# An encoder layer on eight cores: the step of vb moved from the end of the projections to behind kb's

**Trace summary.** How to read it: one execution, slowest core, us unless ns; L and a number is a source line. 1 busy time by engine, 2 the same in 40 slices (tenths; PEclk the granted TensorE clock), 3 DMA queues, 4 the chain that set the end, 5 groups by cost and what they waited for, 6 DMA issues and landing times.

```text
span 428.4 us, 6551 instructions; the slowest of 8 cores (419.5 to 428.4 us)
## 1 busy us (share of the span) xinstructions
PE 374.0 (87%) x2445; PEld 347.4 (81%) x2445; DVE 281.6 (66%) x460; ACT 230.8 (54%) x434; POOL 206.1 (48%) x109
## 2 busy tenths in 40 slices
PE   6998999999878699999996988778778778789997
PEld 5776899999767598888895978768668668689997
DVE  2661414457787679885567687887888878884331
ACT  3744446566657579796454645354354354464440
POOL 4316224457444597514464544544544535565550
PEclk9899999999898969999996999999999999999999
DMA  7774226122206943516454446456456565469620
GB/s 171 214 216 175 82 95 179 58 99 98 99 0 181 256 127 90 159 38 220 133 151 138 147 148 182 151 159 172 148 173 166 147 178 163 140 193 297 226 74 20
DMA packets 22511, 62.79 MB, mean 147 GB/s; under 512 B 3040, under 2 KB 7632, under 8 KB 22480
## 3 DMA queue, kind: packets, MB, share of 16 engines
q1 hardware_dynamic: 22480, 62.38, 49.0%
HBM read 60.71 MB, written 0.84 MB: 144 GB/s over the span
## 4 chain that ended last, share of the span: by engine, by line
PE 39%; DVE 31%; ACT 14%; DMA 7%; issue 6%; SPq 2%; POOL 1%; ACTq 0%; DVEq 0%
DVE act_f L1019 12%; PE bank L1312 8%; ACT w_hi L548 7%; DVE w_lo L834 6%; PE bank L304 5%; PE bank L305 5%; PE bank L306 5%; PE bank L1313 4%; DMA w_raw<-panels 3%; PE bank L1192 2%; DVE x_hl L989 2%; DMA bias<-table_a 2%; DVE gate_in L1008 2%; DMA x_raw<-x_win 2%; DVE q L825 1%
## 5 line engine op out<-in xcount | busy, mean ns | idle before, releaser
L486 POOL TENSOR_TENSOR w_lo<-w_raw,w_hi 128x1024 fp32r<-128x1024 f32 x59 | 158.9, 2696 | 187.7 <-ACT w_hi L548 187.7
L1312 PE MATMUL bank<-x_hl,w_hi 128*128 128x412 f32 x352 | 111.1, 377 | 30.9 <-DVE w_lo L834 26.9
L548 ACT ACTIVATE w_hi<-w_raw 128x1024 fp32r<-128x1024 f32 (+1 forms) x92 | 95.9, 1047 | 27.0 <-PE bank L1313 22.6
L1312 PEld LDWEIGHTS bank<-x_hl,w_hi 128*128 128x128 f32 x352 | 67.2, 191 | 36.6 <-DVE w_lo L834 31.7
L1313 PE MATMUL bank<-x_hl,w_lo 128*128 128x206 f32 x352 | 91.7, 260 | 0.0
L1313 PEld LDWEIGHTS bank<-x_hl,w_lo 128*128 128x128 f32 x352 | 68.5, 195 | 0.0
L1312 PE MATMUL bank<-hidden_hl,w_hi 128*128 128x412 f32 x176 | 53.3, 368 | 2.7 <-DVE w_lo L834 1.5
L834 DVE TENSOR_TENSOR w_lo<-w_raw,w_hi 128x1024 fp32r<-128x1024 f32 (+1 forms) x33 | 43.1, 1307 | 16.8 <-ACT w_hi L548 16.8
L1019 DVE TENSOR_TENSOR act_f<-up_in,gate_act 128x206 f32<-128x206 f32 x22 | 54.0, 2454 | 0.2 <-issue 0.2
L304 PE MATMUL bank<-xh,w_hi 128*128 128x360 f32 (+2 forms) x160 | 50.3, 314 | 2.4 <-DVE squares L806 2.4
L305 PE MATMUL bank<-xl,w_hi 128*128 128x360 f32 (+2 forms) x160 | 48.3, 302 | 0.0
(11 more groups left out here) (131 smaller groups left out, 714.1 us busy)
## 6 DMA issues: line engine op xcount, KB each, us to landing
w_raw<-panels SPq DMA_DIRECT2D x91, 512.0 KB, 4.2
x_raw<-x_win SPq DMA_DIRECT2D x8, 360.0 KB, 5.7
bias<-table_a SPq DMA_DIRECT2D x8, 352.0 KB
bias<-table_a SPq DMA_DIRECT2D x8, 214.5 KB
bias<-table_b SPq DMA_DIRECT2D x8, 201.0 KB
bias<-table_b SPq DMA_DIRECT2D x8, 122.5 KB
x_res<-x_win SPq DMA_DIRECT2D x1, 824.0 KB, 5.2
y_out<-y_sb SPq DMA_DIRECT2D x8, 103.0 KB, 3.9
```

The costliest lines, as they stand in the source:

```text
L486: pool.tensor_tensor(lo[:, :], raw(p)[:, :], f32(hi[:, :]), ALU.subtract).then_inc(w_lo_pool, 1)
L548: act.activation(hi_lo(p)[0][:, cols], raw(p)[:, cols], ACT.Copy).then_inc(w_hi_done, 1)
L1312: pe.matmul(out, w[0], hl.rearrange("p a q -> p (a q)"), start=start, stop=False, skip_group_check=True)
```

**Old kernel.**

| what | value |
|---|---|
| time, median of 3 runs | 430.76 us (430.63 to 432.45) |
| the profiled execution's own time | 430.19 us |
| its span on the slowest core, core 4 | 428.4 us (other cores 419.5 to 427.6) |
| PE, DVE, ACT, POOL busy, share of the span | 87%, 66%, 54%, 48% |
| 113 to 131 us: PE busy | 14.52 of 18.00 us |
| 131 to 149 us: PE, DVE, ACT, POOL busy | 13.90, 12.22, 12.40, 9.70 of 18.00 us |
| 131 to 149 us: mean busy share of the DMA engines | 0.92, at 249 GB/s |
| 165 to 260 us: PE busy | 85.86 of 95.00 us |

**Task.**

```python
h = _rmsnorm(x, norm1_g)
proj = h @ w_in
qa, ka, va, qb, kb, vb = jnp.split(proj, SPLITS, axis=-1)
qa = _rmsnorm(qa.reshape(B, L, NA_HEADS, HEAD_DIM), qn_a_g)
ka = _rmsnorm(ka.reshape(B, L, NA_HEADS, HEAD_DIM), kn_a_g)
...
oa = _neighbourhood_attn(qa, ka, va, rpb_a)
ob = _windowed_gqa(qb, kb, vb, t5_table, sink_b)
mix = jnp.concatenate([_rmsnorm(oa, outn_a_g), _rmsnorm(ob, outn_b_g)], axis=-1)
x = x + mix @ w_out
h = _rmsnorm(x, norm2_g)
x = x + (jax.nn.silu(h @ w_gate) * (h @ w_up)) @ w_down
```

**Modification.** vb's step goes from place 13 to place 9, behind kb's; the four steps of qb follow it. vb's transposes, high parts and low parts run inside the loop of steps. A step takes the bank pair one further on, and va's tiles are finished in the order 2, 3, 4, 5, 0, 1. The high parts of the last step (now qb's fourth) stand behind the exponent of unit 0 on ScalarE, its low parts behind the maximum of unit 1 on VectorE, and its means behind the scores of unit 0 on TensorE.

```diff
--- before.py
+++ after.py
@@ -49,7 +49,7 @@
 
 HALF_D = D // 2
 V_PANELS = [("va", j) for j in range(4)]
-PROJ = [x for j in range(4) for x in (("ka", j), ("qa", j))] + [("kb", 0)] + [("qb", j) for j in range(4)] + [("vb", 0)]
+PROJ = [x for j in range(4) for x in (("ka", j), ("qa", j))] + [("kb", 0), ("vb", 0)] + [("qb", j) for j in range(4)]
 
 OUT = [("outa", k) for k in range(4)] + [("outb", j) for j in range(4)]
 FFN = [x for f in range(NF) for x in (("gate", f), ("up", f))] + [("down", j) for j in range(NF)]
@@ -264,6 +264,11 @@
         NUMBER = {s_: i for i, s_ in enumerate(i for i, (kind, _) in enumerate(PROJ) if kind != "vb")}
         MEANS = 3
 
+        V_ORDER = (2, 3, 4, 5, 0, 1)
+
+        def step_pair(s_):
+            return (s_ + 1) % 3
+
 
         OUT0 = len(V_PANELS) + len(PROJ)
         FFN0 = OUT0 + len(OUT)
@@ -570,14 +575,19 @@
                 act.wait_ge(w_used, len(V_PANELS) + s_ + 1)
 
                 b = s_ - STEP_RING
-                if b >= 0:
+                if b == VB_STEP:
+                    act.wait_ge(mean_done, b + 1)
+                elif b >= 0:
                     act.wait_ge(part_lo, NUMBER[b] + 1)
-                for src, cols in step_banks(s_ % 3, kind):
+                for src, cols in step_banks(step_pair(s_), kind):
                     op = act.activation(squares[s_ % STEP_RING][:, cols], src, ACT.Copy if kind == "vb" else ACT.Square)
                 op.then_inc(squared, 1)
 
             def step_root(s_):
                 kind, _ = PROJ[s_]
+                if kind == "vb":
+                    vb_high()
+                    return
                 act.wait_ge(mean_eps, s_ + 1)
                 x = step_views(root, s_, kind)
                 act.activation(x, x, ACT.Ln).then_inc(rooted, 1)
@@ -621,9 +633,9 @@
             weight_hi(5)
             act.wait_ge(rs_kept, 1)
             act.wait_ge(cleared, 1)
-            for t in range(CHUNKS):
-
-                act.wait_ge(*((v_summed, t + 1) if t < CHUNKS - 1 else (w_used, len(V_PANELS))))
+            for i, t in enumerate(V_ORDER):
+
+                act.wait_ge(*((v_summed, i + 1) if i < CHUNKS - 1 else (w_used, len(V_PANELS))))
                 src, dst, rs = va_parts(t)
                 value_high(dst[:, :, 0:HD], src, rs).then_inc(v_hi, 1)
             weight_hi(6)
@@ -632,18 +644,14 @@
                 long = step_width(PROJ[s_][0]) != NQ
                 if s_ and long:
                     step_root(s_ - 1)
-                if s_ == VB_STEP:
-
-                    step_high(s_ - 1)
                 step_square(s_)
                 if s_ and not long:
                     step_root(s_ - 1)
-                if s_ < VB_STEP:
+                if s_ < len(PROJ) - 1:
                     weight_hi(len(V_PANELS) + s_ + 3)
-                    if s_:
-                        step_high(s_ - 1)
-
-            vb_high()
+                if s_:
+                    step_high(s_ - 1)
+            step_root(len(PROJ) - 1)
 
             def exponent(n):
                 _, _, t = unit(n)
@@ -693,6 +701,8 @@
                     out_half((n - 5) // 2)
                 if n < UNITS:
                     exponent(n)
+                if n == 0:
+                    step_high(len(PROJ) - 1)
                 if n and n - 1 < UNITS:
                     probs_high(n - 1)
                 if n == A_NORM_AT + 6:
@@ -856,28 +866,30 @@
                 op = dve.tensor_copy(rs_tok[0:rows, t0:t1], columns[0:rows, t0:t1])
             op.then_inc(rs_kept, 1)
             dve.wait_ge(rs_kept, 1)
-            for t in range(CHUNKS):
-                dve.wait_ge(v_hi, t + 1)
+            for i, t in enumerate(V_ORDER):
+                dve.wait_ge(v_hi, i + 1)
                 value_low(*va_parts(t)).then_inc(v_lo, 1)
             dve.wait_ge(gains_ready, 1)
-            for s_ in range(len(PROJ) - 1):
+            def vb_low():
+                dve.wait_ge(v_hi, CHUNKS + 1)
+                for t in range(B_CHUNKS + 1):
+                    op = value_low(*vb_parts(t))
+
+                op.then_inc(mean_eps, 1)
+
+            for s_ in range(len(PROJ)):
+                if s_ == VB_STEP:
+                    vb_low()
+                    step_low(s_ - 1)
+                    continue
                 step_mean(s_)
 
                 after_keys = s_ > 0 and PROJ[s_ - 1][0] in ("ka", "kb")
-                if s_ and not after_keys:
+                if s_ and not after_keys and s_ - 1 != VB_STEP:
                     step_low(s_ - 1)
                 step_norm(s_)
                 if after_keys:
                     step_low(s_ - 1)
-            step_low(VB_STEP - 1)
-
-            def vb_low():
-                dve.wait_ge(v_hi, CHUNKS + 1)
-                for t in range(B_CHUNKS + 1):
-                    op = value_low(*vb_parts(t))
-
-                op.then_inc(mean_eps, 1)
-
 
             dve.wait_ge(w_used, len(V_PANELS) + len(PROJ))
             for i in range(3):
@@ -944,7 +956,7 @@
                 if n < UNITS:
                     highest(n)
                 if n == 1:
-                    vb_low()
+                    step_low(len(PROJ) - 1)
                 if n >= 5 and n % 2 == 1:
                     out_sum((n - 5) // 2)
                 if n >= 2 and n - 2 < UNITS:
@@ -1072,11 +1084,11 @@
                     weights_ready(k // 2)
                 pe.wait_ge(x_lo, k + 1)
                 rhs = [w[k // 2 % W_RING][:, 512 * (k % 2):512 * (k % 2) + 512] for w in (w_hi, w_lo)]
-                for t in range(CHUNKS):
+                for i, t in enumerate(V_ORDER):
                     rows = P if t < CHUNKS - 1 else LAST
                     lhs = [x[:, k, P * t:P * t + rows] for x in (xh, xl)]
                     op = product(pe, one(t)[0:rows, :], lhs, rhs, k == 0, k == KT - 1)
-                    if k == KT - 1 and t < CHUNKS - 1:
+                    if k == KT - 1 and i < CHUNKS - 1:
                         op.then_inc(v_summed, 1)
                 if k % 2 == 1:
                     op.then_inc(w_used, 1)
@@ -1109,7 +1121,7 @@
                 else:
                     pe.wait_ge(normed, NUMBER[b] + 1)
                 w = panel(p)
-                for i, (out, cols) in enumerate(step_banks(s_ % 3, kind)):
+                for i, (out, cols) in enumerate(step_banks(step_pair(s_), kind)):
                     if i and s_:
                         step_means(s_ - 1)
                     c = slots_of(kind, cols)
@@ -1148,11 +1160,8 @@
                 group, h, t = unit(n)
                 if n < 2:
 
-                    s_ = max(s_ for s_ in range(len(PROJ)) if s_ % 3 == n)
-                    if s_ == VB_STEP:
-                        pe.wait_ge(squared, s_ + 1)
-                    else:
-                        pe.wait_ge(normed, NUMBER[s_] + 1)
+                    s_ = max(s_ for s_ in range(len(PROJ)) if step_pair(s_) == n)
+                    pe.wait_ge(normed, NUMBER[s_] + 1)
                 if h % 2 == 0 and t == 0:
 
                     pe.wait_ge(part_lo, NUMBER[PROJ.index(("qa" if group == 0 else "qb", h // 2))] + 1)
@@ -1262,7 +1271,7 @@
                 if last:
                     op.then_inc(w_used, 1)
             scores(0)
-            step_means(VB_STEP)
+            step_means(len(PROJ) - 1)
             scores(1)
             for n in range(UNITS):
                 if n + 2 < UNITS:
```

More of the change, by code:

```diff
@@ L858, in _ @@
             dve.wait_ge(rs_kept, 1)
-            for t in range(CHUNKS):
-                dve.wait_ge(v_hi, t + 1)
+            for i, t in enumerate(V_ORDER):
+                dve.wait_ge(v_hi, i + 1)
                 value_low(*va_parts(t)).then_inc(v_lo, 1)
             dve.wait_ge(gains_ready, 1)
-            for s_ in range(len(PROJ) - 1):
-                step_mean(s_)
-                after_keys = s_ > 0 and PROJ[s_ - 1][0] in ("ka", "kb")
-                if s_ and not after_keys:
[L868 to L871, removed]
-            step_low(VB_STEP - 1)
             def vb_low():
@@ L879, in vb_low @@
                 op.then_inc(mean_eps, 1)
+            for s_ in range(len(PROJ)):
[3 more added lines that the diff above has]
+                    continue
+                step_mean(s_)
+                after_keys = s_ > 0 and PROJ[s_ - 1][0] in ("ka", "kb")
+                if s_ and not after_keys and s_ - 1 != VB_STEP:
+                    step_low(s_ - 1)
+                step_norm(s_)
+                if after_keys:
+                    step_low(s_ - 1)
             dve.wait_ge(w_used, len(V_PANELS) + len(PROJ))
```

**Outcome.** Run time went up by 0.81%.

| kernel | median, us | ratio to before (95% interval) |
|---|---|---|
| before, same chip | 430.81 | |
| changed | 434.62 | 1.0081 (1.0052 to 1.0110) |

The change costs 0.8%, 3.5 us at a time of 431 us. Medians are over all runs of a kernel; the ratios leave disturbed runs out.

What follows compares the result with a forecast made beforehand. The prediction took the release of the bias loads of units 3 to 6 to bound the kernel. Loads leaving 3.4 to 4.7 us later shift everything behind: 430.8 + 4.1 = 434.9 us, range 430.5 to 438.0.

Steps and rivals of the forecast that it cites:

- The release sets the time in this stretch, and TensorE's idle time does not: Where the change acts: release of units 3 to 6's bias loads sets the time; earlier scores or steps alone buy nothing.
- The change removes TensorE's stalls between kb and the last q steps: TensorE in the loop of steps: these stalls go away, but they are not on the path; no size given.
- VectorE idles for vb's transposes, so the four q steps start late: VectorE in the loop: vb's low parts wait for transposes ahead of kb's low parts (3.49 us), delaying the q steps.
- Unit 0's maximum starts at 130.7 to 132 us, and from there the loads take 4.0 us: Attention start: maximum 0.91, exponent 0.88, about 0.2 sum read, high part 0.76, low part 1.2; loads leave at 134.7 to 136.
- The loads leave 3.4 to 4.7 us later, and unit 7 and everything behind it shift by about that: Bias queue: loads go out at 134.7 to 136 us in place of 131.3; unit 7 and all behind it follow.
- a little may come back: Later attention units: they may catch up part of the shift; no size given.
- Other side: the q steps run through and unit 0 starts near 125 us: Without vb last, loads leave at 129 us and time ends near 428.4 us; faster by over 0.5% given 0.14.

**Why the prediction came out as it did.**

The changed kernel takes 434.62 us, ratio 1.0081 (1.0052 to 1.0110); forecast were 434.9 us. The main cause of the loss is that the biases of attention units 3 to 6, and in the same queue behind them that of unit 7, are loaded later. These loads wait for the low parts of all q and k steps and for the means or transposes of all steps. With vb last, its transposes ended this wait on every core, and the loads left at 128.7 us (mean of the eight cores); with qb's fourth step last, its parts stand behind the first units of attention, the loads leave at 133.9, and unit 7's maximum starts at 149.8 in place of 145.2 us. With vb's new place kept and the loads released earlier by three edits (biases 3 to 5 released one by one, the last step's parts ahead of the attention, kb's low parts ahead of vb's), unit 7 starts at 144.9 us and the kernel takes 429.5 us, 0.9963 (0.9940 to 0.9986) of before; so no cost of the new order is left to be seen beside this release. That a small one is hidden by what the early loads gain is not excluded, as they were not tried on the kernel before.

Point by point:

- *The release sets the time in this stretch, and TensorE's idle time does not.* Held for the release. In the kernel before, a wait that delays the release alone made it slower by 1.6 us (ratio 1.0038, 1.0010 to 1.0066) with unit 7 3.4 us later, where the change moved unit 7 by 4.6 us and cost 3.5; so the delay alone is shown for about half of the loss, and the rest goes by the run with three edits. Putting the last step's parts ahead of the attention made the kernel no slower, at 433.0 us, although unit 0 then started 2.4 us later.
- *The change removes TensorE's stalls between kb and the last q steps.* Did not hold, and no term of the sum hung on it. On core 4 TensorE is busy 18.0 of 18.0 us from 95 to 113 us, where it was busy 16.3 before, but only 11.4 of 18.0 us from 113 to 131, where it was busy 14.5: it stands idle longer in front of the attention than before.
- *VectorE idles for vb's transposes, so the four q steps start late.* Half right. The idle time is there, 3.54 us on core 2. But with kb's low parts put in front of vb's and nothing else changed, 1.79 us of idle time stayed, a new wait of 3.00 us came behind it, and the time fell by only 0.6 us, within the intervals.
- *Unit 0's maximum starts at 130.7 to 132 us, and from there the loads take 4.0 us.* On the slowest core 131.17 us, and 3.80 us from there to the issue.
- *The loads leave 3.4 to 4.7 us later, and unit 7 and everything behind it shift by about that.* The direction held; the size was read from one core. Between the slowest cores of the two executions the loads move 3.7 us, inside the forecast. But the slowest core before had the latest release of all (131.3 us; the mean was 128.7), so the mean shift is 5.2 us. And not all of it reaches the end: 5.2 us at the issue, 4.6 at unit 7, 3.1 at unit 16, 3.5 at the end. The forecast said that "a little may come back"; with 1.5 us between units 7 and 16 it was a third of the shift there. The two errors nearly cancel, so it is partly luck that the sum came so close.
- *Other side: the q steps run through and unit 0 starts near 125 us.* It starts at 128.7 to 131.2 us on the eight cores, on average 1.6 us later than before; the q steps did not run through any quicker.

How some of the shift comes back is seen in the traces, though no run changed the clock alone. The windows of core 4 before, and then those of core 2 after, from 142 to 157 us (length; busy time and instructions of TensorE, its weight loads, VectorE, ScalarE and GpSimd; TensorE's granted clock; DMA share; GB/s):

```profile
142.00:149.00 7.00, 3.44 (x30) 2.97 (x28) 3.02 (x7) 2.96 (x8) 2.73 (x2) 1.00 0.99 253
149.00:157.00 8.00, 7.69 (x37) 7.11 (x38) 6.28 (x14) 5.88 (x13) 8.00 (x6) 0.57 0.59 153
```

```profile
142.00:149.00 7.00, 7.00 (x46) 6.72 (x46) 5.35 (x12) 5.20 (x14) 3.66 (x3) 0.67 1.04 321
149.00:157.00 8.00, 5.98 (x50) 5.35 (x49) 4.84 (x12) 4.81 (x12) 6.83 (x5) 1.00 0.83 219
```

Before, TensorE is busy 3.44 of 7.00 us ahead of unit 7, and then the clock is down (0.57 on average, between its levels of 1.2 and 2.4 GHz) just when unit 7 starts and TensorE is wanted; units 7 to 16 take 19.6 us (148.06 to 167.63). After, the clock is down from 142 to 149 us (0.67), ahead of the wait for unit 7's bias, and back at 1.00 when unit 7 starts; units 7 to 16 then take 16.7 us (151.98 to 168.69).

All traces agree. Seven kernels on eight cores give 56 of them. In 33 the granted clock is 1.00 from unit 7's maximum to unit 16's, and the stretch takes 16.7 to 16.9 us; in 23 it is 0.82 to 0.91, and the stretch takes 17.5 to 19.6 us. Between the maxima of units 6 and 7 TensorE stands idle 0.3 us on average in the 33, and 2.2 us in the 23, though the ranges overlap.

| kernel | cores at clock 1.00 | units 7 to 16, mean, us |
|---|---|---|
| before | 1 of 8 | 18.2 |
| changed | 8 | 16.7 |
| before, release made late | 7 | 16.9 |
| changed, biases 3 to 5 released early | 1 | 18.1 |
| changed, last parts ahead of the attention | 4 | 17.5 |
| changed, kb's low parts ahead of vb's | 5 | 17.2 |
| changed, all three edits | 7 | 17.0 |

So the kernel before loses 1.5 us in this stretch that the changed kernel does not, and that much of the later start of unit 7 comes back. With biases 3 to 5 released early it goes the other way: unit 7 starts 2.5 us earlier than in the changed kernel, and unit 16 only 1.1 us.

**What to carry to other kernels.**

Before moving the last stage of a loop away, look at what its end releases: here the stage that went last by the new order gated a queue of loads, and a load 6 us further down that queue set the time. A release has to be followed to the last transfer behind it in the same queue, not only to the first. When a shift is priced from one core, take the same landmark on the other cores as well, and expect part of it to be taken up further on; here the granted clock of the stretch behind the wait took it up, so read that clock on every core too.

**What the runs showed of the hardware.**

Two casts of 64 x 206 elements on VectorE that take 0.26 us elsewhere in the same stretch took 1.91 and 2.33 us while GpSimd subtracted weights (timelines of GpSimd and VectorE, changed kernel, core 2):

```profile
120.10 2.39 POOL L491 TENSOR_TENSOR w_lo<-w_raw,w_hi 128x1024 fp32r<-128x1024 f32 x1 [3.52 <-ACT w_hi L553]
122.88 2.34 POOL L491 TENSOR_TENSOR w_lo<-w_raw,w_hi 128x1024 fp32r<-128x1024 f32 x1 [0.38 <-ACT w_hi L553]
```

```profile
120.71 1.91 DVE L835 CAST q<-q 64x206 fp32r<-64x206 f32 x1 [0.89 <-ACT q L609]
...
123.01 2.33 DVE L835 CAST q<-q 64x206 fp32r<-64x206 f32 x1
```

Each cast ends 0.1 us after a GpSimd instruction ends (122.62 behind 122.49, 125.34 behind 125.22), and these casts lie on the way to the release, in the kernel before too (2.44 us for the cast at 122.69). The Trainium skill, page "SBUF — State Buffer", section "Who interferes with whom", states that a VectorE cast can enter a mode in which it needs the ports shared with GpSimd, and that whichever engine issues second then waits for the whole instruction of the other. The trace agrees: both casts start after a subtraction has started, and end with it. With kb's low parts put ahead of vb's, the same two casts of core 0 come after a subtraction (118.95 to 121.33 us) and take 0.26 us each, but a wait of 3.00 us for the next step's means stands in front of them, and the kernel's time moved by 0.6 us, within the intervals. What these waits cost the kernel stays open.
